# Spacing the two seven-product blocks of the down projection, and reordering the reads around it

## The edit

The down blocks are taken in the order 0, 1, 2, 3, 6, 4, 5, 7, and the weights are laid out in that order. The seven-product blocks are 2 and 6, at places 2 and 4 of the side, no longer side by side. VectorE reads and adds the sums of the seven-product blocks in one go after the splits of place 5; before, it read them after block 4's splits and added them after block 7's. VectorE makes the four low splits of the following stage ahead of reading the side's outputs; before, two came after each pair of outputs. `by_output` waits for all its low parts before its first product; before, after the first run of high products. The wait for the final gain moves ahead of the last group's splits.

```diff
--- before.py
+++ after.py
@@ -100,9 +100,10 @@
 WARM = 18
 
 
-SEVEN = (2, 3)
+DOWN_ORDER = (0, 1, 2, 3, 6, 4, 5, 7)
+SEVEN = (2, 6)
 SEVENS = len(SEVEN)
-SUMS_READ, SUMS_ADDED = 4, 7
+SUMS_READ = DOWN_ORDER.index(SEVEN[-1])
 
 SMALL = {}
 N_SMALL = 0
@@ -606,6 +607,7 @@
                 s, n = sub.base, len(bs)
                 both = [quads(s + 2 * i) for i in range(n)]
                 pe.wait_ge(hi_ready, s + 2 * n)
+                pe.wait_ge(lo_ready, s + 2 * n)
                 for h in range(2):
                     for c in range(2):
                         for b, (wh, _) in zip(bs, both):
@@ -614,8 +616,6 @@
                                 mm = add_to(keep[2 * h + c], tile(b, k, 1, h), wh[k, c])
                         if h and c:
                             mm.then_inc(highs_used, 2 * n)
-                        if h == c == 0:
-                            pe.wait_ge(lo_ready, s + 2 * n)
                         for b, (_, wl) in zip(bs, both):
                             for k in range(2):
                                 mm = add_to(keep[2 * h + c], tile(b, k, 0, h), wl[k, c], stop=(b == bs[-1] and k == 1))
@@ -664,16 +664,16 @@
                     pe.wait_ge(acc_taken, n)
                 else:
                     pe.wait_ge(xt_taken, 8)
-                for b in range(8 - ends):
+                for at, b in enumerate(DOWN_ORDER[:len(DOWN_ORDER) - ends]):
                     if side == 0:
                         pe.wait_ge(gl_ready, 28 + 8 * g + b)
                     if b in SEVEN:
                         seven_products(g, side, SEVEN.index(b), keep, acc)
                     else:
-                        eight_products(b, keep, start=(b == 0))
+                        eight_products(b, keep, start=(at == 0))
                 if side == 0:
                     pe.wait_ge(gl_ready, 28 + 8 * g + 7)
-                by_output(range(8 - ends, 8), keep)
+                by_output(DOWN_ORDER[len(DOWN_ORDER) - ends:], keep)
                 blk.add(2)
 
             def gemm_two(R2, tiles, waits, tick):
@@ -1409,14 +1409,14 @@
             def down_pair(g, side):
 
                 own, rest = down_banks(blk.base % 2, side)
-                for b in range(2, 8):
+                for at, b in enumerate(DOWN_ORDER):
+                    if at == SUMS_READ + 2:
+                        act.wait_ge(t_used, SEVENS * (2 * g + side + 1))
+                        act.activation(E1, rest[0], ACT.Copy).then_inc(e1_ready, 1)
                     if b in SEVEN:
                         seven_splits(SEVENS * (2 * g + side) + SEVEN.index(b))
-                    else:
+                    elif at >= 2:
                         splits(2)
-                    if b == SUMS_READ:
-                        act.wait_ge(t_used, SEVENS * (2 * g + side + 1))
-                        act.activation(E1, rest[0], ACT.Copy).then_inc(e1_ready, 1)
                 used.add(16)
                 blk.add(2)
 
@@ -2046,10 +2046,6 @@
                 step(dve.tensor_tensor(E2, acc[3], E1, ALU.subtract))
                 step(dve.tensor_tensor(E3, acc[2], E2, ALU.add))
                 dve.sem_inc(acc_taken, 1)
-
-            def add_sums(n):
-
-                x = [[quarter(n % 2, h, c) for c in range(2)] for h in range(2)]
                 dve.tensor_tensor(x[0][0], x[0][0], E1, ALU.add)
                 dve.tensor_tensor(x[0][1], x[0][1], E2, ALU.add)
                 dve.tensor_tensor(x[1][0], x[1][0], E3, ALU.subtract)
@@ -2068,19 +2064,19 @@
 
                 n = 2 * g + side
                 keep, acc = down_banks(blk.base % 2, side)
-                for b in range(2, 8):
+                for at, b in enumerate(DOWN_ORDER):
+                    if at == SUMS_READ + 2:
+                        take_sums(n, acc)
                     if b in SEVEN:
                         m = SEVENS * n + SEVEN.index(b)
                         weight_sums(m)
                         seven_splits(m)
-                    else:
+                    elif at >= 2:
                         splits(2)
-                    if b == SUMS_READ:
-                        take_sums(n, acc)
-                    if b == SUMS_ADDED:
-                        add_sums(n)
                 used.add(16)
                 blk.add(2)
+                if g < 3 or side == 0:
+                    splits(4)
                 return keep
 
             for g in range(4):
@@ -2101,7 +2097,6 @@
                         for h in range(2):
                             take_output(2 * g + side, keep, h, 0)
                             take_output(2 * g + side, keep, h, 1).then_inc(psum_free, 1)
-                            splits(2)
 
             def gain(h, c):
                 c = slice(WIDE * c, WIDE * c + WIDE)
@@ -2120,10 +2115,9 @@
                 c = slice(3 * WIDE, 4 * WIDE)
                 dve.tensor_scalar(Y[:, h, c], Y[:, h, c], n[:, 2:3], None, ALU.mult).then_inc(out_ready, 1)
 
+            dve.wait_ge(gain_last, 16)
             for side in range(2):
                 keep = down_pair(3, side)
-                if side == 0:
-                    dve.wait_ge(gain_last, 16)
                 for h in range(2):
                     for c in range(2):
                         take_output(6 + side, keep, h, c).then_inc(x_done, 1)
@@ -2276,7 +2268,7 @@
     w = w.reshape(8, 2, P, 2, 2, WIDE)
     subs = np.stack([np.concatenate([w[:, 0, :, :, 0], w[:, 1, :, :, 1]], axis=-1),
                      np.concatenate([w[:, 1, :, :, 0], w[:, 0, :, :, 1]], axis=-1)])
-    return subs.transpose(3, 1, 0, 2, 4).reshape(-1, P, SUB)
+    return subs.transpose(3, 1, 0, 2, 4)[:, list(DOWN_ORDER)].reshape(-1, P, SUB)
 
 
 def weight_stream(a):
```

## What the kernel has to compute

```python
D_MODEL, SEQ, D_FF = 2048, 256, 8192
    h = rms_norm_2(x, norm_mlp_g[l])
    x = x + jnp.square(jax.nn.relu(h @ w_mlp_up[l])) @ w_mlp_down[l]
return rms_norm_2(x, final_g)
```

## The kernel as it stood

| what | value |
|---|---|
| time, median of 3 runs | 2282.59 us (2282.52 to 2282.8) |
| time of the profiled execution | 2282.59 us, span 2280.8 us |
| PE (TensorE) busy | 2264.0 us, 99% |
| DVE (VectorE) busy | 1623.5 us, 71% |
| ACT (ScalarE) busy | 1211.8 us, 53% |
| PE waiting, largest in all | LOG for ACT XT 3.4 us; OP for the POOL queue 1.5; GP for DVE S 1.4; LOG for ACT TH L1407 1.2 |
| window 1881.00 to 1924.00 (group 0, side 1) | PE 43.00 us busy, DVE 35.40, ACT 20.07, PE clock 1.00 |
| window 2228.00 to 2272.00 (group 3, side 1) | PE 42.75 us busy, DVE 40.05, ACT 22.48, PE clock 1.00 |

### Its profile

The page is one execution under the profiler, slowest core; times in us unless marked ns, Lnnn a source line. Parts: engine busy times, 40 slices in busy tenths (PEclk is TensorE's granted clock), DMA queues, the critical chain, the costliest instruction groups (busy, mean ns, idle before and its releaser), DMA issues. The chain is left out here.

```text
span 2280.8 us, 33841 instructions
## 1 busy us (share of the span) xinstructions
PE 2264.0 (99%) x12402; PEld 1942.6 (85%) x12402; DVE 1623.5 (71%) x1968; ACT 1211.8 (53%) x1637; POOL 123.2 (5%) x98
## 2 busy tenths in 40 slices
PE   9999999999999999999999999999999999999998
PEld 8888888888898888888888888888878888888886
DVE  8778878777768556788555555577667677678678
ACT  6446844588754445567444444444544544544554
POOL 0004022000012000000000000012000000000000
PEclk9999999999999999999999999999999999999999
DMA  7455555454546554456665655555555555555563
GB/s 260 173 178 173 185 173 192 163 176 172 171 158 224 175 191 167 169 183 218 239 193 193 195 192 189 188 180 187 183 172 199 184 203 193 193 200 186 191 221 144
DMA packets 117524, 428.99 MB, mean 188 GB/s; under 512 B 13391, under 2 KB 13671, under 8 KB 116888
## 3 DMA queue, kind: packets, MB, share of 16 engines
q1 hardware_dynamic: 114048, 415.29, 53.2%
q0 software_dynamic: 2688, 11.62, 1.5%
q10 hardware_dynamic: 664, 0.36, 0.1%
HBM read 425.04 MB, written 2.18 MB: 187 GB/s over the span
## 5 line engine op out<-in xcount | busy, mean ns | idle before, releaser
L1463 DVE TENSOR_TENSOR WL<-RAW,WH 128x1024 fp32r<-128x1024 f32 x768 | 947.3, 1259 | 321.4 <-ACT WH L1040 317.1
L1040 ACT ACTIVATE WH<-RAW 128x1024 fp32r<-128x1024 f32 x768 | 796.9, 1056 | 533.2 <-PE GP L549 201.9
L523 PE MATMUL GP<-H,WH 128*128 128x512 f32 x3168 | 745.6, 391 | 0.0
L523 PEld LDWEIGHTS GP<-H,WH 128*128 128x128 f32 x3168 | 586.8, 188 | 121.3 <-issue 2.4
L532 PE MATMUL GP<-H,WL 128*128 128x256 f32 x3168 | 401.9, 284 | 0.0
L532 PEld LDWEIGHTS GP<-H,WL 128*128 128x128 f32 x3168 | 393.4, 191 | 9.0 <-issue 1.3
L549 PE MATMUL GP<-WH,H 128*128 128x512 f32 x896 | 222.3, 390 | 0.0
L549 PEld LDWEIGHTS GP<-WH,H 128*128 128x128 f32 x896 | 167.6, 188 | 34.5
L1494 DVE TENSOR_TENSOR S<-GP,LO 128x512 f32<-128x512 f32 (+1 forms) x97 | 66.9, 690 | 129.7 <-ACT LO L1064 129.5
L1064 ACT ACTIVATE LO<-GP 128x512 f32<-128x512 f32 x99 | 58.9, 595 | 173.5 <-PE GP L532 172.3
L523 PE MATMUL GP<-G,WH 128*128 128x512 f32 x576 | 134.7, 390 | 0.0
(11 more groups left out here) (335 smaller groups left out, 2234.9 us busy)
## 6 DMA issues: line engine op xcount, KB each, us to landing
RAW<-w_dram SPq DMA_DIRECT2D x784, 512.0 KB, 4.4
B<-bias_rows POOLq DMA_DIRECT2D x14, 512.0 KB, 6.2
GATE_B<-gates_dram POOLq DMA_DIRECT2D x3, 1024.0 KB, 11.1
X<-x_dram SPq DMA_DIRECT2D x4, 512.0 KB, 7.8
y_dram<-Y SPq DMA_DIRECT2D x4, 512.0 KB, 3.1
GAIN<-final_dram POOLq DMA_DIRECT2D x1, 1024.0 KB, 6.6
ONEHOT<-onehot_dram ACTq DMA_DIRECT2D x1, 148.5 KB
small<-small_dram ACTq DMA_DIRECT2D x1, 90.0 KB, 9.5
```

Source lines behind the costliest of these rows:

```text
L523: mm = pe.matmul(ps[:, n], wh[:, k, n * P:(n + 1) * P], R2[:, k0 + order[4 * j + k]], start=(j == 0 and k == 0), stop=False, skip_group_ch ...
L1040: act.activation(WH[:, slot], RAW[:, full], ACT.Copy).then_inc(hi_ready, 1)
L1463: dve.tensor_tensor(WL[:, low], RAW[:, low], WH[:, sub.base % AHEAD].bitcast(F32), ALU.subtract)\
```

## Timing with the edit

The kernel now needs 1.3% more time.

| | time, us | runs |
|---|---|---|
| before | 2282.56 median (2282.36 to 2282.8) | 4 |
| after | 2313.28 median (2310.61 to 2314.88) | 4 |

The ratio is 1.0134, with a 95% interval of 1.0116 to 1.0151: slower by 30.7 us, above the range given. The profiled execution of after took 2313.81 us, span 2312.0 us. One label ahead of the prediction is off by one: the rows and the window near 1900 us that are called group 0 belong to group 1, counted from 0. Group 0 ends at 1750 us. The change acts in the same way in both.

What follows compares the result with a forecast made beforehand. The prediction took TensorE to bound the kernel, so only its new waits counted: 13.8 + 4.5 + 1.7 + 0.5 = 20.5 us, to 2303.1 us. It forecast 2303 us, range 2297 to 2308, with chance 0.93 of slower.

Steps and rivals of the forecast that it cites:

- TensorE is the bound; only its new waits count.: Whole kernel: TensorE is busy 2264 of 2280.8 us, so VectorE or ScalarE savings are worth nothing; only new TensorE waits count.
- Three waits for the banks, 4.6 us each, 13.8 in all.: After side 1: four splits precede the reads, banks come free near 1928.3, TensorE waits 4.6 us three times, +13.8.
- A wait of 4.5 us for low parts at the last by-output stage, since the sums are added ahead of the last splits.: Last side: sums and low splits take 10 us, while by_output wants all lows after one 5.45 us step, +4.5.
- 1.7 us behind the load of the gain: Last group: the gain holds VectorE until 2195.1; TH is ready at 2199.8, wanted at 2198.2, +1.7.
- 0.5 us in side 1 of the last group: Last group, side 1: TH comes about 1.7 us late, against the 1.2 us wait that spacing the sevens removes, +0.5.
- The sum, 20.5 us.: Whole kernel: 13.8 + 4.5 + 1.7 + 0.5 = 20.5 us of added time, to 2303.1 us.
- The strongest case against: End of side 1: splits finish before the final products, only the 1.2 us wait goes, 2281.4 us; within 0.2% 0.04, faster 0.03.

## Afterwards

### Why the prediction was wrong: the waits were right, the clock behind them was missing

The change made the kernel 30.7 us slower, and the prediction said 20.5 us. **The main cause** is the order in which VectorE works at the end of side 1. It now makes four low splits, the remainders of the next stage's weights, before it reads the side's outputs. The last two splits need tiles that ScalarE can write only after TensorE's last high product, so the banks that TensorE wants next come free 4.6 us late, three times. With this part undone the changed kernel took 2292.8 us instead of 2313.3; with this part alone added, the kernel before took 2306.2 instead of 2282.8. About 14 us of the loss are these waits and about 6 us the half clock behind them.

- *"TensorE is the bound; only its new waits count."* Right as to where to look. The DVE and ACT busy times did not change (1623.5 to 1622.8 and 1211.8 to 1211.0 us).
- *Three waits for the banks, 4.6 us each, 13.8 in all.* Right: each was 4.58 us in the trace (1931.20 to 1935.78), 13.7 in all. The numbers as written, 1928.3 less 1923.82, give 4.5.
- *A wait of 4.5 us for low parts at the last by-output stage, since the sums are added ahead of the last splits.* Right: 4.8 us. With VectorE's reads, the adding of the sums and the place of the wait all put back, the wait there was 0.24 us and the kernel took 2285.4 us. Which of the last two carries how much was not measured.
- *1.7 us behind the load of the gain, 0.5 us in side 1 of the last group.* Right in size: 1.7 and 0.4 us, and VectorE did wait for the load of the gain, until 2216.6 us. The numbers as written (2195.1 + 2.7 + 1.9, less 2198.2) give 1.5, and no run undid this part alone.
- *The sum, 20.5 us.* This is the step that failed. It added idle time and put the slower products behind it at nothing, without a reason. But after each idle stretch of 4.6 us the granted clock was 0.50 (1.2 GHz instead of 2.4) for another 3 to 5 us, and the 32 products there took 8.89, 9.65 and 10.04 us instead of 7.42: 6.3 us. Behind the last wait it was 2.9 us more. A low stretch behind a wait that both kernels have lasted 1.0 us longer in this execution, and 0.3 us came from early in the program, with no cause in the change. 20.6 us of idle time and 9.2 us of clock, with those two, give 31.1, of 31.2 us measured between the two spans.

That the clock is a price of its own was shown by filling the idle time: with 18 products that nobody reads in each of the three waits, which release nothing earlier, the clock stayed at 1.00 and the time fell from 2313.3 to 2306.9 us. That is 6.4 us, and the trace had 6.3 us of slow products. The Trainium skill, "TensorE: Matmul & The Clock Gate", section "What's actually happening", states that the array runs at either 1.2 or 2.4 GHz by how busy it has been. The traces agree, with 0.50 and 1.00 around each idle stretch.

The rows for this term were there before the change. In group 0 TensorE waits 3.4 us for ScalarE's XT, and in the trace of the kernel before the stretch behind it reads:

```profile
1664.50:1666.00 1.50, 1.49 (x6) 1.24 (x7) 1.47 (x3) 0.00 (x0) 0.00 (x0) 1.00 0.70 284
1666.00:1669.40 3.40, 3.40 (x10) 2.61 (x9) 2.44 (x3) 1.06 (x1) 0.00 (x0) 0.50 0.00 0
```

The clock was still 1.00 for 1.5 us behind this wait and fell then. In the changed kernel it was 0.50 from the first product behind the same wait, and the loss was 1.0 us larger. At half clock, 3.4 us of busy time lose 1.7 us. Applied to four longer waits, that would have added about 7 us and put the forecast near 2310 us, as an estimate from that one stretch. The page of the profile showed clock tenths of 9 in every slice of 57 us, which hides a loss of this size; one stretch of a few us behind the longest wait shows it.

The strongest case against, that the four splits are done before the last products, did not come about: VectorE stood idle for 4.8 us with outputs ready to be read. And what the change could win, spacing the two seven-product blocks, was what it was taken to be: alone it took 2281.5 us against 2282.8. The one wait of 1.2 us is gone from its trace, but the difference is too small for its interval (ratio 0.9984 to 1.0003).

### What to carry to other kernels

An engine with spare time still sets the pace where its instruction order ties a release to work that waits for something later: read and release banks first, and split what can't start yet behind that. When the bound engine is TensorE, price a new wait of several us as the wait plus the slow products behind it, from a stretch of the same trace behind a wait of like length, and as a range: here it was 1.5 to 2.9 us for each, and not the same twice behind the same wait. Where such a wait can't be removed, products into a free bank save the second price: here 6.4 us for three waits.

### What the runs showed of the hardware

Idle stretches of TensorE of 3.4 to 4.8 us were each followed by a granted clock of 0.50, at once or, in the kernel before, after 1.5 us of products. The extra time of the next 32 products ranged from 1.5 to 2.8 us and did not follow the length of the wait. With three splits ahead of the reads, three waits of 3.4 us cost another 1.7, 2.8 and 1.7 us (9.07, 10.17, 9.11 against 7.42). With four splits ahead, waits of 4.6 us cost another 2.4, 2.7 and 2.7 us (9.86, 10.07, 10.13), and the same waits in the changed kernel 1.5, 2.2 and 2.6 us. Behind one and the same wait of 4.8 us, ahead of the last by-output stage, it was 2.9 us in the changed kernel and 1.5 us in the same kernel with VectorE's reads put back ahead of its last two splits. The two waits of 1.7 us in the changed kernel's last group were followed by no fall at all; its stretches there read:

```profile
2221.00:2224.00 3.00, 2.71 (x12) 2.26 (x13) 2.76 (x3) 3.00 (x5) 0.00 (x0) 1.00 0.33 134
...
2265.00:2268.00 3.00, 2.78 (x12) 2.33 (x13) 2.80 (x2) 3.00 (x5) 0.00 (x0) 1.00 0.23 91
```

The spread between runs did not follow the number of such stretches. The changed kernel, with five of them behind waits, spread by 4.3 us in four runs, and the kernel before, with one, by 0.4 us in the four timed beside it. But with three splits ahead of the reads, and four stretches, it was 0.8 us in four runs. The kernel before itself spread by 3.1 us in a later set of 13, and the new block order alone, with one stretch, by 3.2 us in ten. Only single executions of each kernel were profiled, so what sets the length of a low stretch stays open.
